# Level products of a gated linear attention as 64-column tiles by token halves, copied out in two halves

**Trace summary.** How to read it: one execution, slowest core, us unless ns; L and a number is a source line. 1 busy time by engine, 2 the same in 40 slices (tenths; PEclk the granted TensorE clock), 3 DMA queues, 4 the chain that set the end, 5 groups by cost and what they waited for, 6 DMA issues and landing times. The chain is left out here.

```text
span 2982.6 us, 30392 instructions
## 1 busy us (share of the span) xinstructions
PE 2880.9 (97%) x12368; PEld 1868.7 (63%) x12368; DVE 1191.7 (40%) x2359; ACT 654.1 (22%) x1218; POOL 88.5 (3%) x115
## 2 busy tenths in 40 slices
PE   9989999999999999999999999999898999999998
PEld 8757788745874444654443444444458877777886
DVE  7853232004771027759313222210227238733321
ACT  2132222212531021320112222200226122222220
POOL 0000000001220000000000000000002000000000
PEclk9999999999999999999999999999999999999999
DMA  5453544423003222112222342222220332233442
GB/s 202 141 206 134 173 154 149 143 87 106 22 22 113 78 71 71 36 40 75 92 74 82 133 155 99 78 78 78 95 72 29 113 129 76 95 132 121 155 151 90
DMA packets 85675, 309.17 MB, mean 104 GB/s; under 512 B 9329, under 2 KB 11377, under 8 KB 85281
## 3 DMA queue, kind: packets, MB, share of 16 engines
q1 hardware_dynamic: 84032, 300.58, 29.8%
q0 software_dynamic: 1504, 6.64, 0.6%
HBM read 306.14 MB, written 1.05 MB: 103 GB/s over the span
## 5 line engine op out<-in xcount | busy, mean ns | idle before, releaser
L498 PE MATMUL ps<-sb 128*128 128x256 f32 (+1 forms) x7216 | 2188.9, 465 | 24.9 <-ACT sb L1366 10.9
L498 PEld LDWEIGHTS ps<-sb 128*128 128x128 f32 x7216 | 1374.7, 191 | 826.3 <-issue 663.2
L2170 DVE SCALAR_TENSOR_TENSOR sb<-sb 128x512 f32<-128x512 f32 (+1 forms) x480 | 275.4, 615 | 8.7
L2341 DVE SCALAR_TENSOR_TENSOR sb<-sb 128x512 f32<-128x512 f32 (+1 forms) x176 | 101.0, 615 | 341.8 <-ACT sb L2314 340.2
L2277 DVE SCALAR_TENSOR_TENSOR sb<-ps,sb 128x256 f32<-128x256 f32 x48 | 21.7, 480 | 254.5 <-PE ps L498 254.5
L2313 ACT COPY sb<-ps 128x512 f32<-128x512 f32 (+1 forms) x88 | 42.2, 480 | 353.6 <-PE ps L498 353.6
L2229 ACT ACTIVATE sb<-sb 128x512 f32<-128x512 f32 (+1 forms) x48 | 24.6, 522 | 422.8 <-DVE sb L2243 390.3
L1387 PE MATMUL ps<-sb 128*128 128x512 f32 x256 | 110.4, 593 | 0.0
L1506 PE MATMUL ps<-sb 128*128 128x64 f32 x672 | 84.1, 290 | 3.6 <-DVE sb L1663 3.6
L1387 PEld LDWEIGHTS ps<-sb 128*128 128x128 f32 x256 | 48.5, 190 | 61.7 <-issue 61.7
L1506 PEld LDWEIGHTS ps<-sb 128*128 128x128 f32 x672 | 83.2, 207 | 4.8 <-DVE sb L1663 4.0
(11 more groups left out here) (342 smaller groups left out, 2104.1 us busy)
## 6 DMA issues: line engine op xcount, KB each, us to landing
sb<-in_w SPq DMA_DIRECT2D x567, 512.0 KB, 3.3
sb<-in_two POOLq DMA_DIRECT2D x2, 1088.0 KB, 7.9
sb<-in_x SPq DMA_DIRECT2D x2, 512.0 KB, 3.8
sb<-in_ctx POOLq DMA_DIRECT2D x1, 1024.0 KB, 8.1
sb<-in_v_bias POOLq DMA_DIRECT2D x2, 512.0 KB, 4.9
out_xt<-sb SPq DMA_DIRECT2D x1, 1024.0 KB, 4.8
sb<-in_par SPq DMA_DIRECT2D x1, 764.0 KB, 7.0
sb<-in_s5b POOLq DMA_DIRECT2D x1, 512.0 KB, 7.5
```

The source lines that it names most:

```text
L498: ins = pe.matmul(o[:, i * n:(i + 1) * n], w, rhs(k), start=(k == 0), stop=(k == kt - 1))
L2170: ve.scalar_tensor_tensor(out=o_, in0=s_, scalar=pc(("conv_dw", l, j), m + e), in1=o_, op0=ALU.mult, op1=ALU.add).then_inc(vector_steps, V ...
L2341: ve.scalar_tensor_tensor(out=o_, in0=z2[e][:, g, 0:c, j:j + TX], scalar=pc(("ffn_dw", l, j), g * FT + m), in1=o_, op0=ALU.mult, op1=ALU.a ...
```

**Timings so far.**

- time, median of 3 runs: 2996.06 us (2988.11 to 3004.27)
- the profiled execution's own time: 2984.49 us
- its span: 2982.6 us
- mean granted TensorE clock: 0.983
- TensorE matmuls (PE) busy: 2880.9 us, 97%, 12368 records
- weight loads (PEld) busy: 1868.7 us, 63%
- VectorE (DVE) busy: 1191.7 us, 40%
- ScalarE (ACT) busy: 654.1 us, 22%
- GpSimd (POOL) busy: 88.5 us, 3%

**Reference program.**

```python
def step(state, inp):
    qc, kc, vc, gc = inp
    qf, kf, vf = ...
    cum = jnp.cumsum(gc.astype(jnp.float32), axis=-2)
    o_inter = jnp.einsum('bhcd,bhde->bhce', qf * jnp.exp(cum), state)
    diff = cum[:, :, :, None, :] - cum[:, :, None, :, :]
    decay = jnp.exp(jnp.where(mask, diff, -jnp.inf))
    att = jnp.einsum('bhid,bhjd,bhijd->bhij', qf, kf, decay)
    o = o_inter + jnp.einsum('bhij,bhje->bhie', att, vf)
    last = cum[:, :, -1:, :]
    new_state = jnp.exp(last[:, :, 0, :])[..., None] * state + jnp.einsum(
        'bhcd,bhce->bhde', kf * jnp.exp(last - cum), vf)
    return new_state, o
```

**Change tried.** The four products of level 0, in which one 64-token half asks the other, take only the 64 key tokens as weights. The products of levels 1 to 6 are split into two token halves: each takes the 64 tokens of its half as weights, meets the 32 asking tokens of the same half, and writes the 64 partitions of its half. A level's results then take 128 columns of a bank (256 for level 0) in place of 256. Levels 0 to 2 share one bank and levels 3 to 6 another, in place of four banks. Level 0 is copied out without a mask, and each later level by two masked copies over 64 partitions.

```diff
--- before.py
+++ after.py
@@ -1490,21 +1490,30 @@
                                        mrows(d)[:, w * P:(w + 1) * P], start=True, stop=True)
                 ins.then_inc(tensor_jobs, close_job(("D", l, u, "cs"[w])))
 
+        LEVEL_BANK = [(0, 1, 2), (3, 4, 5, 6)]
+
+        def level_col(lev):
+            return 0 if lev == 0 else (256 + 128 * (lev - 1) if lev < 3 else 128 * (lev - 3))
+
         def t_gla_att(l, u, ph, i, d, tt):
             need_o, need_s = needs(l, ph, i)
             if need_o:
-                for j in range((LEVELS + 1) // 2):
-                    levs = range(2 * j, min(2 * j + 2, LEVELS))
-                    pe.wait_ge(vector_steps, at(("QK", l, u, levs[-1])))
-                    pe.wait_ge(pool_steps, at(("Kp", l, u, levs[-1])))
+                for j in range(2):
                     o = open_job(("at", l, u, j))
-                    for lev in levs:
-                        m = 64 >> lev
+                    for lev in LEVEL_BANK[j]:
+                        pe.wait_ge(vector_steps, at(("QK", l, u, lev)))
+                        pe.wait_ge(pool_steps, at(("Kp", l, u, lev)))
                         for hd in range(GH):
-                            x = (lev % 2) * GH + hd
-                            asks = QK[:, hd, lev, :].rearrange("p (a e b) -> p a e b", e=2, b=m)[:, :, 1 - d, :]
-                            ins = pe.matmul(o[:, x * HALF:(x + 1) * HALF].rearrange("p (a b) -> p a b", b=m), QK[:, hd, lev, :], asks,
-                                               start=True, stop=True)
+                            if lev == 0:
+                                ins = pe.matmul(o[64 * d:64 * d + 64, hd * HALF:(hd + 1) * HALF], QK[:, hd, 0, 64 * d:64 * d + 64],
+                                                QK[:, hd, 0, 64 * (1 - d):64 * (1 - d) + 64], start=True, stop=True)
+                                continue
+                            for w in range(2):
+                                toks = slice(64 * w, 64 * w + 64)
+                                x = level_col(lev) + 32 * hd
+                                asks = QK[:, hd, lev, toks].rearrange("p (a e b) -> p a e b", e=2, b=64 >> lev)[:, :, 1 - d, :]
+                                ins = pe.matmul(o[toks, x:x + 32].rearrange("p (a b) -> p a b", b=64 >> lev), QK[:, hd, lev, toks], asks,
+                                                start=True, stop=True)
                     ins.then_inc(tensor_jobs, close_job(("at", l, u, j)))
                 o = open_job(("at", l, u, "d"))
                 for hd in range(GH):
@@ -1669,7 +1678,7 @@
                 tok = slice(tt * P, (tt + 1) * P)
                 po.wait_ge(scalar_steps, at(("free", ("k", l, 3))))
                 if u > 0 and needs(l, *list(units(l))[u - 1][0:2])[0]:
-                    po.wait_ge(tensor_jobs, at(("job", ("at", l, u - 1, 3))))
+                    po.wait_ge(tensor_jobs, at(("job", ("at", l, u - 1, 1))))
                 for lev in range(LEVELS):
                     po.wait_ge(scalar_steps, at(("E", l, u, lev)))
                     po.tensor_tensor(halves(QK[:, :, lev, :], lev, d), halves(kT[:, :, tok], lev, d), halves(E[:, :, lev, :], lev, d),
@@ -1686,14 +1695,22 @@
             if needs(l, ph, i)[0]:
                 for lev in range(LEVELS):
                     m = 64 >> lev
-                    ve.wait_ge(tensor_jobs, at(("job", ("at", l, u, lev // 2))))
-                    x = TWO_MASK + (d * LEVELS + lev) * HALF
-                    mk = two[:, x:x + HALF].bitcast(U32).rearrange("p (a b) -> p a b", b=m).unsqueeze(1).to_broadcast([P, GH, HALF // m, m])
-                    x = (lev % 2) * GH * HALF
-                    got = bank(("at", l, u, lev // 2))[:, x:x + GH * HALF].rearrange("p (h a b) -> p h a b", h=GH, b=m)
-                    last = lev % 2 or lev == LEVELS - 1
+                    j = 0 if lev < 3 else 1
+                    ve.wait_ge(tensor_jobs, at(("job", ("at", l, u, j))))
                     ve.wait_ge(vector_steps, V.n)
-                    ve.copy_predicated(halves(att[:, d], lev, 1 - d), mk, got).then_inc(vector_steps, V.step(("free", ("at", l, u, lev // 2)) if last else None))
+                    x = level_col(lev)
+                    if lev == 0:
+                        rows = slice(64 * d, 64 * d + 64)
+                        ve.tensor_copy(att[rows, d, :, 64 * (1 - d):64 * (1 - d) + 64],
+                                       bank(("at", l, u, j))[rows, 0:4 * HALF].rearrange("p (h c) -> p h c", h=GH)).then_inc(vector_steps, V.step())
+                        continue
+                    for w in range(2):
+                        rows = slice(64 * w, 64 * w + 64)
+                        c = TWO_MASK + (d * LEVELS + lev) * HALF + 32 * w
+                        mk = two[rows, c:c + 32].bitcast(U32).rearrange("p (a b) -> p a b", b=m).unsqueeze(1).to_broadcast([64, GH, 32 // m, m])
+                        got = bank(("at", l, u, j))[rows, x:x + 128].rearrange("p (h a b) -> p h a b", h=GH, b=m)
+                        ve.copy_predicated(halves(att[rows, d, :, rows], lev, 1 - d), mk, got).then_inc(
+                            vector_steps, V.step(("free", ("at", l, u, j)) if w and lev in (2, LEVELS - 1) else None))
                 ve.wait_ge(tensor_jobs, at(("job", ("at", l, u, "d"))))
                 ve.wait_ge(vector_steps, V.n)
                 ve.copy_predicated(att[:, d], bc4(C["ident"].bitcast(U32)), bank(("at", l, u, "d")).rearrange("p (h c) -> p h c", h=GH)).then_inc(
```

**Effect.** Change in run time: -0.49%.

| | before | after |
|---|---|---|
| time, median of 20 runs | 2995.77 us (2976.22 to 3004.59) | 2974.75 us (2968.51 to 2988.78) |
| ratio | | 0.9951, 95% interval 0.9932 to 0.9971 |
| the profiled execution's own time | 2984.49 us | 2988.72 us |
| its span | 2982.6 us | 2986.8 us |
| PE busy, matmul records | 2880.9 us, 12368 | 2867.4 us, 12944 |

The changed kernel is 0.49% faster, about 15 us of 2996. The ratio goes by the means of the 20 runs, 2992.9 and 2978.4 us; the medians lie 21.0 us apart. The profiled execution of the changed kernel is one of its longer ones: from 224 to 299 us, far ahead of the attention, its mean granted TensorE clock was 0.75, where it was 1.00 in the kernel before and in a second profiled execution of the changed kernel, which took 2971.10 us and began layer 0's level products 17.5 us earlier.

A forecast was written before the change was run, and what follows sets the result against it. TensorE and VectorE were taken to bound the attention side by side, neither with much slack. Layer 0 minus 5 and layer 1 plus 1 to 2 gave 3 to 4 us less of 2996: 2992 us, range 2974 to 3010.

The forecast's parts named there:

- What bounds the stages: Gated linear attention, both layers: TensorE busy throughout layer 0's slice, VectorE busy 14.09 of 15 us in layer 1's.
- The pace of the new products: Level products on TensorE, both layers: 1,248 records at an estimated 60 ns, 75 us in place of 84.1.
- The 9 us: TensorE's forecast saving on level products: 6 us in layer 0's eight units, 3 us in layer 1's four.
- the case to the fast side: Column halves load side by side, 30 ns per record: TensorE gives 40 us, VectorE caps near 15, 2980 us; faster 0.22.
- Layer 0: Layer 0's attention: VectorE's slack takes most of the added copy time, about 5 of TensorE's 6 us stay saved.
- The copies: VectorE, per unit: twelve half copies at 0.35 us and one plain, about 5.6 us against 4.3, 1.3 us more.
- Layer 1: Layer 1's attention: copies on the path add 5 us, more than TensorE's 3 us saving; net plus 1 to 2.
- The slower case: Each small copy costs 0.45 us whatever its width, VectorE paces both layers, 2 us per unit, 3018 us; slower 0.12.
- The likeliest case: Whole kernel: 3 to 4 us less of 2996, no change that shows, 2992 us; within 0.5% had chance 0.66.

**Why the prediction was right or wrong.**

**The outcome and its cause.** The time fell by 0.49% (ratio 0.9951, 0.9932 to 0.9971), about 15 us. The forecast was no change that shows; this one is small but clear of the noise. The main cause is that TensorE works on the two 64-column halves of its array side by side. A product with 128 weight columns and 64 moving ones came every 111 ns per record; the records of the half products start in pairs 4 ns apart, a pair every 58 ns, 29 ns per record. A unit's level products take 3.38 us in place of 6.20. With every half product taken from one token half and so put into the same column half (the other half's results are missing), all else equal, they took 6.00 us, layer 0's attention took 171.7 us in place of 157.7, and the kernel ran at 1.0005 of before (0.9984 to 1.0026): no gain shows any more. The Trainium skill, "TensorE: Matmul & The Clock Gate", Part 3 on packing small matmuls, states about 4 ns between the starts of matmuls in different tiles of the array; this trace agrees, with 4 ns.

**What bounds the stages: right.** The forecast said that both engines have little slack, with TensorE the pace in layer 0 and VectorE in layer 1. Layer 0's stretch, from its first level product to its last output, followed TensorE (175.5 to 157.7 us), and layer 1's followed VectorE (70.2 to 75.7 us, though TensorE had less to do).

**The pace of the new products: wrong, and the step that failed.** The forecast took 60 ns per record, from 64 records of line 906, matmuls with 64 rows and 64 columns in alternate column halves that were busy for 4.1 us, 64 ns each, and got 75 us for 1,248 records, 9 us less. The rows show 46.9 us, 37 us less. 58 ns is right for one half; what was missed is that two halves go at once. The row was misread: its records alternate on TensorE with 64 of line 910 of the same shape, and the profile counts the busy time of each line by itself.

```profile
248.53 0.28 PE L910 MATMUL ps<-sb 64*64 64x64 f32 x4
248.65 0.28 PE L906 MATMUL ps<-sb 64*64 64x64 f32 x4
```

```profile
L793 PE MATMUL ps<-sb 64*64 64x64 f32 x896 | 27.0, 220 | 0.3 <-issue 0.3
```

From 248.53 to 248.65 us four records start, about 30 ns each. Line 793, on its own with the same shape in alternate halves, says it plainly: 27.0 us for 896 records, 30 ns each. So do the products of line 1321 with 128 rows and 32 weight columns in four column groups: 56.5 us for 384 records of 512 moving columns, 147 ns each, against 436 ns (1223.7 us for 2,808) where 128 weight columns are used. The 9 us had a second fault. They compare 60 ns with a mean of 125 ns that holds blocks at the lower clock; at the usual 111 ns, 104 records at 60 ns are 6.24 us against 6.20, no gain at all. The prediction named two halves at once as the case to the fast side, 30 ns per record, 40 us from TensorE and about 15 left behind VectorE, 2980 us, but not as the likeliest. (1,248 records at 30 ns are 37 us, which is 47 less than 84.1 and not 40; the measured mean is 38 ns.)

**Layer 0: right in sign, mis-sized.** The forecast was 5 us less; the stretch lost 17.8. Eight units save 2.82 us of products each, 22.6 us. Two blocks of products had run at the half clock before (10.07 and 9.73 us where 6.20 is usual) and with the products that follow cost about 10 us; they ran at the full clock after. The same two were slow with the split copies alone (10.26 and 9.92 us) and the first of them with all products in one column half (9.70), while in no kernel whose products go to both halves did a block in layer 0 take more than 4.41 us. So these 10 us came with the faster products, but no run shows what the clock answered to. Against that TensorE waited 4.08 and 3.68 us for VectorE ahead of the outputs, and both times most of the outputs behind ran at the half clock, which cost them about 2.9 us each. -22.6 - 10.0 + 7.8 + 5.8 is -19.0; 1.2 us are left open.

**The copies: the size was near, the place right.** The forecast was 1.3 us more per unit. In one unit of layer 1 the seven copies took from 2291.15 to 2295.56, 4.41 us before, and the thirteen from 2291.91 to 2297.40, 5.49 us after, 1.08 us more. VectorE's timeline before and after:

```profile
2291.15 4.30 DVE L1696 COPY_PREDICATED sb<-sb,ps 128x256 f32<-128x256 uint32 x7
2295.56 0.76 DVE L1699 COPY_PREDICATED sb<-sb,ps 128x512 f32<-128x512 uint32 x1
```

```profile
2291.91 0.43 DVE L1704 COPY sb<-ps 64x256 f32<-64x256 f32 x1
2292.44 4.86 DVE L1712 COPY_PREDICATED sb<-sb,ps 64x128 f32<-64x128 uint32 x12
2297.40 0.73 DVE L1716 COPY_PREDICATED sb<-sb,ps 128x512 f32<-128x512 uint32 x1
```

Half the elements at 345 ns against 524 ns is no half price, and twelve replace six. With the split copies alone and the products of before, layer 0's stretch stayed the same (175.4 us) and layer 1's grew by 4.1 us, close to the 5 forecast, though 1.6 of them are outputs of one unit at the lower clock; the kernel ran at 1.0028 (1.0003 to 1.0054).

**Layer 1: right in sign, too small.** The forecast was 1 to 2 us more; 5.5 came. Its parts were 5 us more from the copies and 3 less from the products. With the split products alone layer 1 became 1.9 us shorter, with the copies alone it grew by 4.1, so 3.3 us come only with the whole change. The rows show what goes with it. The faster TensorE stands idle ahead of the outputs for VectorE's copies, 12.9 us in layer 1 against 4.7 (16.7 us in a second profile of the changed kernel). Behind its waits of 2.92, 2.86 and 7.10 us seven or eight of the 16 pairs of output records took 0.43 us or more, the clock's lower level of 1.2 GHz, in place of 0.22 (in the second case after four pairs at the upper level). Three of four units have their 16 pairs in 5.1 to 5.4 us, while only one had before, with the products alone and with the copies alone, the others 3.6 us. VectorE waits for these outputs in turn. The two more at about 1.7 us would be the 3.3; no run took the clock's fall away by itself, so this part is read from the rows and not shown. The whole change also differs from both single ones in that it uses two banks in place of four and releases the products level by level. VectorE waited for the level products ahead of its copies for only 0.5 us over the kernel (5.0 before), so the banks cost little by such waits; no run tested them alone. In layer 1's first unit the products gain next to nothing: they follow VectorE's products level by level and take 6.26 us, 6.43 before. The Trainium skill, "TensorEngine Tiling (Array Packing)", Performance Considerations, warns that tiling speeds up TensorE but not the copies out of PSUM, which may then become the bottleneck; these traces agree, with TensorE's wait for the last copy in layer 1 up from 4.7 to 9.1 us where only the products are split, and from 4.7 to 20.6 us over the kernel with the whole change.

**The slower case: didn't come.** It gave each half copy 0.45 us whatever its width and 3018 us in all. The half copies took 345 ns on average; in one unit of layer 1 eight of them took 0.28 to 0.32 us and four 0.43 to 0.45.

**The time.** 2992 us was forecast with 2974 to 3010 as the range; 2974.75 is at its lower end, and the change lies where its fast case lay. The likeliest case was off by the products' pace. That the time stayed in the range owes something to luck: layer 0 gave 12.8 us more than forecast, and layer 1 took back 4 us more. The best of both parts wasn't the change: the split products with the old whole copies left both stretches together 10.0 us shorter than the change did (223.4 against 233.4 us), though the times of the two kernels, 0.9935 and 0.9951 of before, do not separate them.

**What to carry to other kernels.**

Where small products are bound by their weight loads, split them so that neighbours in the order go to different column halves; the gain is not the smaller tile but that two are loaded and run at once, here 29 against 58 ns per record. Split the products without splitting the copies: write each tile to the place where one whole copy still reads it, since a copy of half the elements cost two thirds of a whole one; here that was worth 10.0 us over the two stretches. When a pace is taken from a line of a profile, see first whether another line's records run between its own: 64 ns became 30. Before such a change, find which stages the faster engine will have to wait in; there it gives nothing, and its clock may fall as well.

**What the runs showed of the hardware.**

- Loads of the two column halves overlap although both use all 128 rows. In the changed kernel the weight loads, 133 to 138 ns long each at the full clock, start alternately 4 and 54 ns apart; in the kernel that uses one half only, 58 or 59 ns apart.
- The order need not alternate strictly. With eight records of one half and then eight of the other the two streams still overlapped, and a unit took 3.91 us against 3.38 with strict alternation and 6.00 in one half.
- VectorE's seven differences of a unit took 4.30 us in one unit of layer 1 and 6.44 us in the next one, with the same shapes. In the first GpSimd was busy for 0.20 us of the stretch, in the second for 4.81. The windows of the kernel after (length; busy us of PE, PEld, DVE, ACT, POOL; granted clock; DMA share; GB/s):

```profile
2287.40:2291.80 4.40, 4.40 (x62) 4.15 (x59) 4.31 (x8) 2.17 (x6) 0.20 (x1) 1.00 0.01 4
2306.70:2313.20 6.50, 5.78 (x67) 4.98 (x63) 6.42 (x7) 4.75 (x13) 4.81 (x5) 1.00 0.20 62
```

  The same 6.45 us stood in the third unit of the kernel with the products alone, whose unit took 19.2 us against 15.8. GpSimd's key products wait for TensorE's level products of the unit before; that wait, 21.3 us over the kernel before, is gone. So GpSimd's work moved beside other work of VectorE: VectorE's differences grew from 54.3 to 58.6 us over the kernel, while its products for the asking half fell from 45.7 to 32.6 us, 610 to 458 ns each with the same shape. That one engine slows the other was seen side by side, not tested.
